# Keys and values of the memory for the second layer, computed in the first layer's expert stage

## The diff under test

In the second layer's dense stage, the loads of `xattn_w_kv`, the matmuls of keys and values and the splits and copies that belong to them are gone. They are made in the first layer's expert stage: the four slabs are loaded into the two buffers of `first_gate`, which that stage has stopped using by then, behind the loads of experts 3, 5, 7 and 9. Ahead of each of the experts 5 to 12 TensorE makes one bank (four banks of keys, four of values, all by plain 32-bit matmuls) in PSUM bank 0, and ScalarE copies it to the `extra` buffer. That buffer held the first up slab of expert 1 in both layers. In the second layer this slab's rows now go partly to the place of the memory, partly to `extra` once the keys have been read, and the slots of the ring are dealt out anew, so that expert 0's up slabs load earlier and its down slabs later. The loops over the experts of the first layer are unrolled on the sync engine, TensorE and ScalarE.

```diff
-PLAN1, LANDED1, HELD1 = ring_plan([(s, 1) for s in (0, 1, 2, 3, 4, 5, 0, 1, 2, 3, 4, 0, 5, 1, 2, 3)])
+class Dense:
+    def __init__(self, slots, memory):
...
+DENSE = (Dense((0, 1, 2, 3, 4, 5, 0, 1, 2, 3, 4, 0, 5, 1, 2, 3), 1), Dense((0, 1, 2, 3, 4, 5, 0, 1, 2, 3, 4, 5), 0))
...
+FIRST_JOB = 5
+JOBS = 8
+MEMORY_JOB_SIGNALS = ("xk", "xk", "xk", "xk", "xv0", "xv0", "xv1", "xv2")
...
-    m.xkT = view(KD, T, at=16384)
-    m.xqT, m.xv = view(KD, T, at=base), view(NT, D)
+    xk, xv = m.extra[:, 0:KD * T], m.extra[:, KD * T:KD * T + NT * D]
+    m.xkT = (view(KD, T, at=16384), xk.rearrange("p (k n) -> p k n", n=T))
+    m.xqT = view(KD, T, at=base)
+    m.xv = (view(NT, D), xv.rearrange("p (t n) -> p t n", n=D))
     m.xp, m.xpT = view(NT, XH, T), view(NT, XH, T)
...
-    m.down_rows = m.memT[:, :, :].rearrange("p k n -> p (k n)").rearrange("p (c n) -> p c n", n=D)
-    m.second_up = m.extra[:, :].rearrange("p (c n) -> p c n", n=D)
+    m.memory_weights = [m.first_gate[:, i].rearrange("p c n -> p (c n)").rearrange("p (k n) -> p k n", n=BANK) for i in range(2)]
+    extra_rows = m.extra[:, :].rearrange("p (c n) -> p c n", n=D)
+    mem_rows = m.memT[:, :, :].rearrange("p k n -> p (k n)").rearrange("p (c n) -> p c n", n=D)
+    m.second_up = ((extra_rows[:, 0:2], extra_rows[:, 2:4]), (mem_rows, extra_rows[:, 0:2]))
+    m.down_rows = extra_rows[:, 2:4]
...
+    if l == 0:
+        for j in range(2):
+            whole(DENSE[l].w_xk + j, d["xattn_w_kv"], j * BANK, BANK)
...
+    def second_up(half):
+        rows = slice(2 * half, 2 * half + 2)
+        sp.dma_start(m.second_up[l][half], expert("w_up", 1, 0)[:, rows]).then_inc(m.s("second_up_loaded"), 16)
+    if l == 0:
+        sp.dma_start(m.extra[:, :].rearrange("p (c n) -> p c n", n=D), expert("w_up", 1, 0)).then_inc(m.s("second_up_loaded"), 16)
+    else:
+        sp.wait_ge(*m.at("xv2_full", l))
+        second_up(0)
     for j in range(2):
-        whole(W_XQ + j, d["xattn_w_q"], j * BANK, BANK)
+        whole(DENSE[l].w_xq + j, d["xattn_w_q"], j * BANK, BANK)
+    if l == 0:
+        for j in range(2):
+            whole(DENSE[l].w_xv + j, d["xattn_w_kv"], D + j * BANK, BANK)
     for j in range(2):
-        whole(W_XV + j, d["xattn_w_kv"], D + j * BANK, BANK)
-    for j in range(2):
-        whole(W_XO + j, d["xattn_w_o"], j * BANK, BANK)
+        whole(DENSE[l].w_xo + j, d["xattn_w_o"], j * BANK, BANK)
...
-    into_slot(4, "w_down", 0, 0, 0)
-    into_slot(0, "w_gate", 1, 0, 0)
-    last_down(0)
-    into_slot(1, "w_gate", 1, 1, 0)
+    if l == 0:
+        into_slot(4, "w_down", 0, 0, 0)
+        into_slot(0, "w_gate", 1, 0, 0)
+        last_down(0)
+        into_slot(1, "w_gate", 1, 1, 0)
+    else:
+        into_slot(0, "w_gate", 1, 0, 0)
+        into_slot(1, "w_gate", 1, 1, 0)
+        for n in range(2):
+            into_slot(GATE_SLOTS + n, "w_up", 0, n, 0)
+        sp.wait_ge(*m.at("xs_full", l))
+        second_up(1)
     sp.wait_ge(*m.at("xo_full", l))
     for n in range(2):
         sp.dma_start(m.first_gate[:, n], expert("w_gate", 0, n)).then_inc(m.s("first_gate_loaded"), 16)
-    if l == L - 1:
-        sp.wait_ge(*m.at("xv2_full", l))
+    if l == 0:
+        for n in range(2):
+            into_slot(GATE_SLOTS + n, "w_up", 0, n, 0)
+    else:
         sp.dma_start(m.down_rows, expert("w_down", 1, 0)[:, 0:2]).then_inc(m.s("down_rows_loaded"), 16)
-    for n in range(2):
-        into_slot(GATE_SLOTS + n, "w_up", 0, n, 0)
+        into_slot(4, "w_down", 0, 0, 0)
+        last_down(0)
     sp.wait_ge(*m.at("out2_full", l))
...
+    def expert_slabs(e):
         into_slots(GATE_SLOTS, up_down, e, e, 3, skipped=1)
-        ring_wait(m, sp, LAST_SLOT, l * HELD1_LAYER[LAST_SLOT] + HELD1[LAST_SLOT] - 1 + e)
+        ring_wait(m, sp, LAST_SLOT, HELD_AT[l][LAST_SLOT] + DENSE[l].held[LAST_SLOT] - 1 + e)
         sp.dma_start(slab(m, LAST_SLOT, 4, D), expert("w_down", e, 1)).then_inc(m.landed[LAST_SLOT], 16)
         into_slots(0, ("w_gate",), e + 1, e - 1)
+    def memory_weights(j):
+        if j == 0:
+            sp.wait_ge(m.s("gu_full"), 3)
+        else:
+            sp.wait_ge(*m.at("xk_full" if j < 3 else "xv0_full", 1, (1, 3, 1)[j - 1]))
+        sp.dma_start(m.memory_weights[j % 2], d["xattn_w_kv"][1].rearrange("(k p) n -> p k n", p=P)[:, :, j * BANK:(j + 1) * BANK])\
+            .then_inc(m.s("memory_weights_loaded"), 16)
+    if l == 0:
+        for e in range(3, E - 1):
+            expert_slabs(e)
+            if FIRST_JOB - 2 <= e < FIRST_JOB - 2 + JOBS and (e - FIRST_JOB) % 2 == 0:
+                memory_weights((e - FIRST_JOB) // 2 + 1)
+    else:
+        with sp.Fori(3, E - 1) as e:
+            expert_slabs(e)
...
     pe.wait_ge(*at("u_gelu", l))
-    memory_keys(0)
+    if l == 0:
+        memory_keys(0)
     probability_columns(0)
     pe.wait_ge(*at("v_gelu", l))
-    pe.wait_ge(*at("xk0_cols", l))
+    if l == 0:
+        pe.wait_ge(*at("xk0_cols", l))
     scores(1)
     attended(0)
     pe.wait_ge(*at("v_norm", l))
...
-    memory_keys(1, (0,))
+    if l == 0:
+        memory_keys(1, (0,))
     probability_columns(1)
-    memory_keys(1, (1,), range(0, 3))
+    if l == 0:
+        memory_keys(1, (1,), range(0, 3))
     attended(1)
-    memory_keys(1, (1,), range(3, KD))
+    if l == 0:
+        memory_keys(1, (1,), range(3, KD))
     pe.wait_ge(*at("gm_rows", l))
-    memory_keys(2, (0,))
+    if l == 0:
+        memory_keys(2, (0,))
     pe.wait_ge(*at("br_xn", l))
     pe_columns(m, m.xn, m.s("br_T"))
-    memory_keys(2, (1,))
-    into_residual(W_OUT1, H_OUT, "br_cols_d", 4, "out1_full", lambda: next_columns("x_mixed", "h2_T", (0,)), at("xk_cols", l, 2))
-    memory_keys(3, (0,))
+    if l == 0:
+        memory_keys(2, (1,))
+    into_residual(DENSE[l].w_out, DENSE[l].h_out, "br_cols_d", 4, "out1_full", lambda: next_columns("x_mixed", "h2_T", (0,)),
+                  None if l else at("xk_cols", l, 2))
+    if l == 0:
+        memory_keys(3, (0,))
     next_columns("x_mixed", "h2_T", (1,))
-    memory_keys(3, (1,))
+    if l == 0:
+        memory_keys(3, (1,))
     pe.wait_ge(*at("h2_cols_d", l))
...
-    memory_values(0)
+    if l == 0:
+        memory_values(0)
+    pe.wait_ge(*at("xk_cols", l))
     pe.wait_ge(*at("xq_cols", l))
     for t in range(NT):
         for h in range(XH):
             for k in range(2):
                 ins = mm(ps[:, 4 + 2 * t + h // 2, (h % 2) * T:(h % 2 + 1) * T], m.xqT[:, 2 * h + k, t * P:(t + 1) * P],
-                         m.xkT[:, 2 * h + k, :], start=k == 0, stop=k == 1)
+                         m.xkT[l][:, 2 * h + k, :], start=k == 0, stop=k == 1)
...
-    memory_values(1)
+    if l == 0:
+        memory_values(1)
+    else:
+        turned_probabilities()
     pe.wait_ge(*at("xpT_a", l))
...
+        if l == 0 and FIRST_JOB <= e < FIRST_JOB + JOBS:
+            pe.wait_ge(*memory_job_read(m, e - FIRST_JOB))
...
-    with pe.Fori(3, E - 1) as e:
-        expert(e)
+    def memory_job(j):
+        if j == 0:
+            pe.wait_ge(*at("mem_whole", 0))
+        if j % 2 == 0:
+            pe.wait_ge(*at("memory_weights_loaded", 0, 16 * (j // 2 + 1)))
+        w = m.memory_weights[j // 2 % 2]
+        if j < 4:
+            for i in range(2):
+                c = (2 * (j % 2) + i) * P
+                for k in range(KD):
+                    ins = mm(ps[:, 0, i * T:(i + 1) * T], w[:, k, c:c + P], m.memT[:, k, :], start=k == 0, stop=k == KD - 1)
+            ins.then_inc(s("xk_full"), 1)
+        else:
+            t = j % 2
+            for k in range(KD):
+                ins = mm(ps[:, 0, :], m.memT[:, k, t * P:(t + 1) * P], w[:, k, :], start=k == 0, stop=k == KD - 1)
+            ins.then_inc(s(MEMORY_JOB_SIGNALS[j] + "_full"), 1)
+    if l == 0:
+        for e in range(3, E - 1):
+            if 0 <= e - FIRST_JOB < JOBS:
+                memory_job(e - FIRST_JOB)
+            expert(e)
+    else:
+        with pe.Fori(3, E - 1) as e:
+            expert(e)
     expert(E - 1, last=True)
...
-    with act.Fori(0, E - 1) as e:
-        expert(e)
+    def memory_job(j):
+        name = MEMORY_JOB_SIGNALS[j]
+        if j < 4:
+            act.wait_ge(*at("xk_full", 1, j + 1))
+            go(m.xkT[1][:, 2 * j:2 * j + 2, :], two(ps[:, 0, :]), ACT.Copy).then_inc(s("xk_cols"), 1)
+        else:
+            act.wait_ge(*at(name + "_full", 1, j - 3 if name == "xv0" else 1))
+            half = (j - 4) // 2
+            go(m.xv[1][:, j % 2, half * BANK:(half + 1) * BANK], ps[:, 0, :], ACT.Copy).then_inc(s(name + "_rows"), 1)
+    if l == 0:
+        for e in range(E - 1):
+            if 0 <= e - FIRST_JOB < JOBS:
+                memory_job(e - FIRST_JOB)
+            expert(e)
+    else:
+        with act.Fori(0, E - 1) as e:
+            expert(e)
     expert(E - 1)
...
+    ahead = DENSE[l].h_xo + (0 if l == 0 else 2)
+    for q in range(DENSE[l].h_xq + 2, ahead):
         split(q)
     dve.wait_ge(*at("xs_scale", l))
     for t in range(NT):
```

(147 more changed lines are left out.)

126 lines of the change are left out of this document (68 added, 58 removed).

## What the kernel has to compute

```python
mem_n = rms_norm(mem, mem_norm_g)              # (1, 256, 1024), does not depend on the layer
for l in range(2):
    ...                                        # mixing and attention
    x = x + merged @ w_out[l]
    x = x + memory_cross_attention(rms_norm(x, xattn_norm_g[l]), mem_n, xattn_w_q[l], xattn_w_kv[l], xattn_w_o[l])
    x = x + expert_choice_moe(rms_norm(x, ffn_norm_g[l]), w_router[l], w_gate[l], w_up[l], w_down[l])

def memory_cross_attention(h, mem_n, w_q, w_kv, w_o):
    q = (h @ w_q).reshape(b, s, 4, 256) * 256 ** -0.5          # s = 256
    kv = (mem_n @ w_kv).reshape(b, m, 2, 4, 256)               # w_kv: 1024 x 2048, 8 MB a layer
    k, v = kv[:, :, 0], kv[:, :, 1]
    p = softmax(einsum('bshd,bmhd->bhsm', q, k))
    return einsum('bhsm,bmhd->bshd', p, v).reshape(b, s, 1024) @ w_o

def expert_choice_moe(...):                    # 16 experts of 32 tokens; w_gate, w_up, w_down 1024 x 1024 each
```

## Where the time went without the edit

| what | us |
|---|---|
| time, median of 3 (lowest, highest) | 2177.51 (2176.49, 2179.96) |
| profiled execution: its own time | 2180.58 |
| profiled execution: span | 2178.7 |
| TensorE (PE) busy | 1909.3 (88%) |
| VectorE (DVE) busy | 917.8 (42%) |
| ScalarE (ACT) busy | 740.2 (34%) |
| chain that ended last, share of PE | 67% |
| the same, share of DMA | 24%, all of it the loads of `w_up` |

### One profiled run, no edit

The page is one execution under the profiler, slowest core; times in us unless marked ns, Lnnn a source line. Parts: engine busy times, 40 slices in busy tenths (PEclk is TensorE's granted clock), DMA queues, the critical chain, the costliest instruction groups (busy, mean ns, idle before and its releaser), DMA issues.

```text
span 2178.7 us, 37795 instructions
## 1 busy us (share of the span) xinstructions
PE 1909.3 (88%) x16712; PEld 1289.5 (59%) x16712; DVE 917.8 (42%) x1327; ACT 740.2 (34%) x1047; POOL 45.5 (2%) x65
## 2 busy tenths in 40 slices
PE   9999976666779999877666689999999999999998
PEld 7897322222228896322122239577999896779996
DVE  6445210111106454210111127548677475486774
ACT  5544211111106453211111125326444354264442
POOL 2000000000001000000000000000000000000000
PEclk9999988888889999988888899999999999999999
DMA  9365999999997277999999996014754270138540
GB/s 335 135 240 229 408 428 428 429 429 429 428 418 291 78 270 299 400 429 428 428 429 428 429 406 234 3 47 150 257 183 172 78 259 12 66 131 262 183 166 20
DMA packets 141908, 592.35 MB, mean 272 GB/s; under 512 B 5808, under 2 KB 59264, under 8 KB 116560
## 3 DMA queue, kind: packets, MB, share of 16 engines
q1 hardware_dynamic: 140672, 586.68, 68.1%
q0 software_dynamic: 1104, 3.70, 0.5%
HBM read 589.30 MB, written 1.05 MB: 271 GB/s over the span
## 4 chain that ended last, share of the span: by engine, by line
PE 67%; DMA 24%; DVE 3%; ACT 2%; issue 1%; SPq 1%; DVEq 0%; POOL 0%; POOLq 0%; ACTq 0%
PE ps L609 37%; DMA ring<-in_w_up 24%; PE ps L1360 11%; PE ps L2556 3%; PE ps L973 2%; PE ps L2605 1%; PE ps L1392 1%; PE ps L1402 1%; PE ps L626 1%; DVE ring_lo L585 1%; PE ps L1098 1%; PE ps L1177 1%; PE ps L1202 1%; DMA area<-in_mem 1%; SPq L830 1%
## 5 line engine op out<-in xcount | busy, mean ns | idle before, releaser
L1360 PE MATMUL ps<-ring,area 128*32 128x512 f32 x1728 | 291.2, 730 | 180.0 <-DMA ring<-in_w_up 180.0
L585 DVE TENSOR_TENSOR ring_lo<-ring,slab_hi 128x2048 fp32r<-128x2048 f32 (+2 forms) x141 | 311.9, 2215 | 203.0 <-ACT slab_hi L580 202.9
L580 ACT ACTIVATE slab_hi<-ring 128x2048 fp32r<-128x2048 f32 (+2 forms) x141 | 261.0, 1853 | 259.4 <-PE ps L609 245.6
L1360 PEld LDWEIGHTS ps<-ring,area 128*32 128x32 f32 x1728 | 67.8, 131 | 361.9 <-DMA ring<-in_w_up 206.8
L609 PE MATMUL ps<-hT_hi,slab_hi 128*128 128x256 f32 x832 | 234.2, 281 | 0.3 <-DVE ring_lo L585 0.3
L609 PE MATMUL ps<-hT_hi,ring_lo 128*128 128x256 f32 x832 | 232.7, 280 | 0.0
L609 PE MATMUL ps<-hT_lo,slab_hi 128*128 128x256 f32 x832 | 232.4, 279 | 0.0
L1653 ACT ACTIVATE area<-ps 128x512 f32<-128x512 f32 x32 | 19.1, 597 | 603.2 <-PE ps L1360 563.2
L2050 DVE COPY area<-ps 128x256 f32<-128x256 f32 x32 | 13.6, 424 | 453.0 <-PE ps L1268 453.0
L1392 PE MATMUL ps<-ring,area 128*32 128x512 f32 x984 | 122.2, 617 | 47.7 <-DVE area L2081 32.6
L609 PEld LDWEIGHTS ps<-hT_hi,slab_hi 128*128 128x128 f32 x832 | 156.5, 188 | 0.9 <-DVE ring_lo L585 0.7
(11 more groups left out here) (449 smaller groups left out, 3251.1 us busy)
## 6 DMA issues: line engine op xcount, KB each, us to landing
ring<-in_w_down SPq DMA_DIRECT2D x59, 2048.0 KB, 25.3
ring<-in_w_up SPq DMA_DIRECT2D x58, 2048.0 KB, 20.2
ring<-in_w_gate SPq DMA_DIRECT2D x56, 2048.0 KB, 15.0
ring<-in_w_ffn_up SPq DMA_DIRECT2D x44, 1024.0 KB, 8.3
ring<-in_w_in SPq DMA_DIRECT2D x18, 2048.0 KB, 12.4
ring<-in_w_ffn_down SPq DMA_DIRECT2D x10, 2048.0 KB, 7.7
ring<-in_xattn_w_kv SPq DMA_DIRECT2D x8, 2048.0 KB, 16.8
area<-in_w_gate SPq DMA_DIRECT2D x6, 2048.0 KB, 12.6
```

The source lines that it names most:

```text
L580: return m.nc.scalar.activation(hi, whole, ACT.Copy)
L585: return m.nc.vector.tensor_tensor(lo, whole, hi, ALU.subtract)
L1360: ins = mm(ps[32 * g:32 * g + CAP, 1, :], m.tokT[:, k, :], rows[:, (g % 2) * BANK:(g % 2 + 1) * BANK], start=k == 0, stop=k == KD - 1)
```

## Expected

The prediction took DMA to bound the first layer's expert stage and TensorE the second layer's dense stage. Cost 19.6 us minus gain 21 us gave -1.4 us, with perhaps one more on splits: 2175.5 us, range 2165 to 2185.

## Timing with the edit

Change in run time: +0.34%.

The kernel with the change takes 2183.95 us (median; 2182.81 to 2189.29) against 2177.04 us before: a ratio of 1.0034, 95% interval 1.0022 to 1.0046. It is 6.9 us slower.

The account below looks back on a forecast made before the run.

Parts of the forecast that it names:

- 1 us more for the splits: Beyond the net of -1.4 us, perhaps one more microsecond saved on splits.
- TensorE's added banks are hidden: First layer's expert stage: a bank of about 7 us per expert fits ahead of a 17.56 us wait for the up slab.
- The price of the loads: First layer's expert stage, DMA-bound: four more slabs of 2.097 MB, 8.39 MB at 429 GB/s, cost 19.6 us.
- Which matmuls return nothing: Second layer's dense stage: the first key bank, 7 us, lay behind the exponentials (4.49 us after a maximum) and returns nothing.
- the 21 us: Second layer's dense stage: of 51 us gross removed matmuls, 21 us return, because the keys filled waits and values covered the softmax.
- up to the queries: Second layer's dense stage, keys: banks two and three give about 5 us, bank four gives 2.
- the values ahead of the memory scores: Second layer's dense stage: the first half of the values, in an unbroken 33.64 us with the queries, returns about 10 of 11 us.
- those behind the scores: Second layer's dense stage: the second half of the values, 9.78 us, covered the softmax and gives 4 us back.
- The second expert stage moves with its start: Second expert stage: bytes and prefetch depth stay, so it starts earlier by what the dense stage gains.
- The other side: Second layer's dense stage: softmax and attention waits come out almost whole, 13 us return, 2184 us; slower by over 0.2%: chance 0.21.

## Review

### Why the prediction was wrong

The prediction gave 2175.5 us, most likely no measurable change; the kernel takes 2183.95 us against 2177.04 us. Its own terms, 19.6 us of cost, 21 us of gain and perhaps 1 us more for the splits, give 2175.1 to 2176.1 us from 2177.5 us, so the sum stands.

**The main cause.** The change adds four slabs of 2 MB to a stage in which DMA is busy all the time, and takes about 51 us of matmuls (28.9 us for the keys, 96 of 0.233 us for the values) from a stage in which most of them ran while other engines were being waited for. The first costs 22 us, the second returns 16 us. Both were measured by leaving out the four loads alone: the kernel then took 2161.53 us, its second dense stage started at 697.92 us as in the kernel before (698.06) instead of 720.05 us, and took 155.8 us instead of 171.5 us.

**TensorE's added banks are hidden: right, but for a misread row.** The prediction set a bank of 7 us against a wait of 17.56 us for an up slab. That row is the slab's transfer; TensorE waited only 3.05 us of it, and in the first layer's expert stage at most 7.9 us an expert. The bank just fitted. With each bank cut to one eighth of its matmuls the second dense stage started only 0.56 us earlier, which is within the spread of three executions with the same expert stage (719.86 to 720.68 us), and the kernel took 2184.71 us.

**The price of the loads, forecast as 8.39 MB at 429 GB/s = 19.6 us: right in kind, too small.** It measured 22.0 us in the trace. The rate was that of the expert slabs, whose rows are 16 KB long in HBM; a bank of `xattn_w_kv` comes in rows of 2 KB. Around its transfers the core moved 403 to 405 GB/s over 10 us, and with as many bytes of expert weights in 16 KB rows 423 to 429 GB/s and the stage 1.3 us shorter. The rest of the 2.4 us was not settled.

**Which matmuls return nothing: right in kind.** The prediction took the first bank of keys as hidden behind the exponentials, and of the 51 us it counted 21 us. The first bank in fact returned less than nothing: from the first scores to the second ones the kernel took 11.05 us before and 12.49 us after. Most of the removed time turned into waiting: TensorE's waits in this stage grew from 2.4 to 28.8 us.

**The step that failed: the 21 us.** They were a sum of latencies at full clock, with no term for what the clock does in the new waits. By parts: 7 us were forecast up to the queries, 5.3 us came (71.3 to 66.1 us from the first scores to the queries); 10 us for the values ahead of the memory scores, 8.4 us came (33.7 to 25.3 us); 4 us for those behind the scores, 2.7 us came (19.8 to 17.1 us); the rest of the stage lost 0.5 us. Sum 15.9 us, so the further 1 us that the prediction allowed for the splits did not show either. In the kernel before, the keys and values kept TensorE busy and the granted clock was 1.00 throughout. After, TensorE waits 7.2, 4.7, 4.1 and 5.5 us, and behind each wait the granted clock is 0.50 to 0.52: sixteen turned-probability records take 3.32 and 3.67 us, and 1.97 us at full clock, the queries 24.54 us, and 22.76 us with the waits filled. The Trainium skill says so on its page "TensorE: Matmul & The Clock Gate", section "HAM oscillation — how this bites in real kernels", for waits on DMA: the wait re-throttles TensorE and the next burst starts cold. This trace agrees, with 0.50 at 726 to 732 us behind 7.2 us of waiting, for waits on ScalarE and VectorE as well.

**How much of it the clock is.** With matmuls whose product nobody reads put into the four waits, three places on the chain ran at full clock and were 1.4, 1.8 and 1.6 us shorter (11.06 instead of 12.49 us, 22.76 instead of 24.54 us, 2.95 instead of 4.51 us): 4.8 us of the 5.1 us between 21 and 15.9 us. Had they run so in the changed kernel, the three parts would have returned 6.7, 10.1 and 4.3 us against the 7, 10 and 4 us forecast. Behind the remaining wait, that of 4.7 us, the slow clock cost 0.1 us, as the chain ran there through VectorE. Not all of it came back: the dense stage was 3.4 us shorter and the kernel 3.7 us closer to the one before, because a fall of the clock now came in the output projection and cost 1.56 us. A fifth filled place moved that fall again and brought nothing (2179.59 us). Why it comes there stays open.

**The second expert stage moves with its start: right.** It started 6.1 us later, and the transfer of the third expert's up slab began 6.1 us later too.

**The other side.** The prediction named 2184 us as the strongest way to a slower kernel, by waits that come out almost whole and 13 us returned. That the time fits is partly luck: 16 us returned and not 13, the loads cost 22 us and not 19.6 us, and the two errors nearly cancel.

### What to carry to other kernels

Before work is moved out of a stage that an engine fills to the brim, read what that work stood behind: matmuls that cover a wait return only the part that outlasts it, here 16 of 51 us in all, the clock's loss included. Price what the move adds by the stage that takes it, at the rate of those very rows: bytes put into a stage with DMA at a share of 1.01 cost their full time, here 22 us. And where the removed work was what kept TensorE busy, add a term for the clock: three waits of 4 to 7 us here cost 1.4 to 1.8 us each in what followed them, a fourth cost 0.1 us because the chain ran through another engine there, and cheap matmuls in the waits gave 3.4 us back.

### What the hardware showed beyond that

- Rows of 2 KB against rows of 16 KB with the queue always full: 403 to 405 against 423 to 429 GB/s over windows of 10 us that hold one 2 MB slab among longer rows. The two also lie in different matrices, so that the length alone does it is not shown.
- The clock also fell where TensorE was busy most of the time: 0.72 at 756 to 762 us in the kernel with four waits filled, behind idle spells of no more than 1.8 us between 743 and 756 us, and 0.75 at 743 to 750 us in the one with five, behind waits of 1.6 and 1.1 us. Behind the same two waits the changed kernel without fillers kept 1.00 from 738 to 747 us, so the runs give no rule for it.
- Unrolling the loop of twelve experts on three engines cost nothing that shows: without the loads the stage ended within 0.14 us of the kernel before.
